# The order of TensorE's value matmuls in a software-pipelined neighbourhood attention

### What is the reference?

```python
def row_block(r):
    ...
    s_loc = jnp.einsum('bnqhd,binkhd->bhnqik', qr, kr) * scale + bias
    s_loc = jnp.where(mask, s_loc, -jnp.inf)
    s_ctx = jnp.einsum('bnqhd,bjhd->bhnqj', qr, kc) * scale
    s_all = jnp.concatenate([s_loc..., s_ctx], axis=-1)
    p = jax.nn.softmax(s_all, axis=-1)
    return jnp.einsum('bhnqik,binkhd->bnqhd', p_loc, vr) + jnp.einsum('bhnqj,bjhd->bnqhd', p_ctx, vc)
...
o_c = neighbourhood_attn(na_h(cq), na_h(ck), na_h(cv), na_h(ckc), na_h(cvc), rpb)
y_c = o_c.reshape(B, S, BR_W) * jax.nn.silu(cz)
...
y_cc = softmax_attn(na_h(cqc), na_h(ckc), na_h(cvc)).reshape(B, L, BR_W) * jax.nn.silu(czc)
```

### What was edited?

In the stream of TensorE `values` of a step is issued right behind `transposes` of the same step; before, the values of step s - 1 stood there, and the last step's came at the end. In the stream of VectorE `post` of a complete group is issued one step later than that group's last step; before, two steps later. No instruction is added or taken away, no buffer changes, and ScalarE's stream is as it was.

```diff
@@ pe_na
         for e in steps:
             if e["s"] + 2 < len(steps):
                 scores(steps[e["s"] + 2])
             transposes(e)
-            if e["s"]:
-                values(steps[e["s"] - 1])
-        values(steps[-1])
+            values(e)
@@ dve_na
         maxima(steps[0])
         maxima(steps[1])
+        late = None
         for e in steps:
             probs(e)
             if e["s"] + 2 < len(steps):
                 maxima(steps[e["s"] + 2])
-            if e["s"] >= 2 and steps[e["s"] - 2]["last"]:
-                post(steps[e["s"] - 2])
-        for e in steps[-2:]:
-            if e["last"]:
-                post(e)
+            if late:
+                post(late)
+            late = e if e["last"] else None
+        post(late)
```

### Where does the old version spend its time?

The page is one execution under the profiler, slowest core; times in us unless marked ns, Lnnn a source line. Parts: engine busy times, 40 slices in busy tenths (PEclk is TensorE's granted clock), DMA queues, the critical chain, the costliest instruction groups (busy, mean ns, idle before and its releaser), DMA issues.

```text
span 3272.8 us, 39408 instructions
## 1 busy us (share of the span) xinstructions
PE 3109.8 (95%) x15890; PEld 2496.3 (76%) x15890; DVE 1517.1 (46%) x2084; ACT 1193.2 (36%) x1926; POOL 72.8 (2%) x118
## 2 busy tenths in 40 slices
PE   7999999999999999989999699999999899989998
PEld 5778888777788878768887488868877688668666
DVE  4645445544545564482424532263345543542344
ACT  4334223434533442272333421262223533431342
POOL 1000000010000000000000000100000000000100
PEclk9999999999999999999999899999999999999999
DMA  4242332330422211102110021312121112011322
GB/s 169 97 147 103 109 123 90 117 139 14 149 96 90 102 66 58 46 17 71 39 65 20 1 74 49 106 38 73 39 71 46 42 64 84 20 69 66 110 68 77
DMA packets 41260, 247.26 MB, mean 76 GB/s; under 512 B 5481, under 2 KB 5489, under 8 KB 17313
## 3 DMA queue, kind: packets, MB, share of 16 engines
q1 hardware_dynamic: 30528, 204.30, 17.7%
q0 software_dynamic: 10592, 40.99, 3.7%
HBM read 241.07 MB, written 4.19 MB: 75 GB/s over the span
## 4 chain that ended last, share of the span: by engine, by line
PE 87%; DVE 6%; ACT 3%; issue 1%; DMA 1%; SPq 0%; DVEq 0%; ACTq 0%; POOLq 0%
PE PS L726 14%; PE PS L727 14%; PE PS L728 14%; PE PS L707 7%; PE PS L706 7%; PE PS L708 7%; PE PS L674 2%; PE PS L672 2%; PE PS L673 2%; PE PS L1111 1%; PE PS L1138 1%; DVE SMALL L2185 1%; PE PS L907 1%; DMA W<-in_w 1%; PE PS L1001 1%
## 5 line engine op out<-in xcount | busy, mean ns | idle before, releaser
L726 PE MATMUL PS<-HHX,WHX 128*128 128x512 f32 (+1 forms) x1600 | 564.5, 353 | 35.9 <-DVE WLM L2035 31.0
L727 PE MATMUL PS<-HL,WHX 128*128 128x512 f32 (+1 forms) x1600 | 565.2, 353 | 0.0
L1405 ACT ACTIVATE WHX<-W 128x2048 fp32r<-128x2048 f32 x108 | 186.1, 1723 | 612.2 <-DMA W<-in_w 390.5
L726 PEld LDWEIGHTS PS<-HHX,WHX 128*128 128x128 f32 x1600 | 306.7, 192 | 80.8 <-issue 33.0
L728 PE MATMUL PS<-HHX,WLX 128*128 128x512 f32 (+1 forms) x1024 | 354.2, 346 | 0.0
L727 PEld LDWEIGHTS PS<-HL,WHX 128*128 128x128 f32 x1600 | 305.3, 191 | 40.8
L2035 DVE TENSOR_TENSOR WLX<-W,WHX 128x2048 fp32r<-128x2048 f32 x60 | 137.5, 2292 | 373.8 <-ACT WHX L1405 373.7
L707 PE MATMUL PS<-HL,WH 128*128 128x512 f32 x672 | 265.4, 395 | 0.0
L706 PE MATMUL PS<-HH,WH 128*128 128x512 f32 x672 | 263.3, 392 | 0.0
L708 PE MATMUL PS<-HH,WL 128*128 128x512 f32 x672 | 261.7, 389 | 0.0
L2035 DVE TENSOR_TENSOR WL<-W,WH 128x2048 fp32r<-128x2048 f32 x68 | 155.9, 2292 | 221.5 <-ACT WH L1405 221.5
(11 more groups left out here) (451 smaller groups left out, 5905.5 us busy)
## 6 DMA issues: line engine op xcount, KB each, us to landing
W<-in_w SPq DMA_DIRECT2D x172, 1024.0 KB, 4.7
XC<-in_wm POOLq DMA_DIRECT2D x12, 1024.0 KB, 5.0
H<-in_wm POOLq DMA_DIRECT2D x12, 1024.0 KB, 5.7
W<-in_wb SPq DMA_DIRECT2D x24, 512.0 KB, 3.3
W<-in_w SPq DMA_DIRECT2D x8, 768.0 KB, 4.0
PR<-in_nbias POOLq DMA_DIRECT2D x12, 256.0 KB, 2.8
ARENA<-in_nbias POOLq DMA_DIRECT2D x12, 256.0 KB, 2.9
X<-in_x SPq DMA_DIRECT2D x2, 1024.0 KB, 6.4
```

The lines of the kernel that those rows point to most:

```text
L726: pe.matmul(dst, wh[:, s, c], hi[:, k, t0:t1], start=k == 0, stop=False)
L727: pe.matmul(dst, wh[:, s, c], lo[:, k, t0:t1], start=False, stop=False)
L1405: act.activation(dst[:, s, 0:n], W[:, s, 0:n], ACT.Copy).then_inc(wh_ready[s], 1)
```

### What were the times without the change?

| | before |
|---|---|
| median of 3 runs | 3274.26 us |
| the profiled execution: its own time, its span | 3274.6 us, 3272.8 us |
| granted TensorE clock, mean | 0.980 |
| PE busy in the span | 3109.8 us, 95% |
| DVE busy | 1517.1 us, 46% |
| ACT busy | 1193.2 us, 36% |

### What did the forecast say?

The prediction took TensorE to bound both attentions: 36 stalls of 0.75 us add 27 us, the drains give 6 us back, so +21 us (about 12 in layer 0, 9 in layer 1) to 3295.5 us, range 3289 to 3301 us.

### What happened to the run time?

Slower: a run takes 0.82% more time than it did.

| | before | changed |
|---|---|---|
| median | 3274.43 us (4 runs, 3273.87 to 3276.98) | 3300.54 us (4 runs, 3300.22 to 3304.2) |
| profiled execution: its own time, its span | 3274.6 us, 3272.8 us | 3300.97 us, 3299.3 us |
| granted TensorE clock, mean | 0.980 | 0.981 |
| PE busy | 3109.8 us | 3112.5 us |
| DVE busy, ACT busy | 1517.1 us, 1193.2 us | 1516.3 us, 1193.5 us |

The kernel is slower: ratio 1.0082, 95% interval 1.0065 to 1.0097, or 26 us. Each engine in the table is busy for as long as before within 3 us, so the time came in as waiting.

What follows compares the result with a forecast made beforehand.

Steps and rivals of the forecast that it cites:

- the time until the first bank is full and its copy starts: Between transposes and values: first bank full about 0.55 us after the transposes start, copy starting 0.03 us later.
- TensorE bounds the stage, and the copy of the transposed banks was hidden behind the scores of the next pair: Both attentions: TensorE groups follow without a gap; ScalarE's copy to NAT, hidden behind scores, moves onto TensorE's path.
- The stall in each step is 0.75 us, 27 us in all: Each of 36 steps: values start 0.55 + 0.03 + 1.08 + 0.11 = 1.77 us after the transposes instead of 1.02.
- The drain gives back 6 us: Last two steps of layer 0: gaps of 0.79, 0.94 and 1.23 us go, 2.96 us; layer 1 should drain alike.
- The clock stays at full: TensorE's clock should not fall, as it was 1.00 in a stretch with only 7.55 us of 11 busy.
- The earlier gate multiply on VectorE is off the path: VectorE's gate multiply, issued earlier by the change, is off the path; no time was counted for it.
- The other side, a copy that hides behind the transposes bank by bank, at 3268 us: Strongest counter-case: copies hide almost wholly behind the transposes, leaving only the shorter drain: 3274.3 - 6 = 3268 us.

### Why the time rose, and why the prediction came out short

The prediction said 3295.5 us, 21 us more; 26 us more were measured. Layer 0 gave 15.2 and layer 1 11.7 us of it, where 12 and 9 were forecast. Direction and mechanism hold, and one term was too small: the time until the first bank is full and its copy starts.

- **TensorE bounds the stage, and the copy of the transposed banks was hidden behind the scores of the next pair.** Right, and this is the main cause. With values right behind their own transposes, the copy lies between them on TensorE's path. TensorE started on values 1.94 us after the transposes instead of 1.02, and a steady step took 5.07 us instead of 4.15. With ScalarE copying each bank twice, the kernel took 65 us longer in the new order (one execution) and 14 in the old. With the scores put between transposes and values of a step, TensorE did not idle ahead of the values of a latent step, and the kernel took 3277.04 us, 4 us above the kernel before timed beside it. That order also shortened a latent step to 3.97 us, for a reason that no run isolates, so the 4 us are not the price of the same-step order alone.
- **The stall in each step is 0.75 us, 27 us in all.** This step failed. It was 0.92 us, 33 us in all. The sum had the first bank full at half of the group of transposes, 0.55 us, and the copy starting 0.03 us later, 0.58 us in all. The copy started 0.75 us after the first transpose: the bank was full after 0.67 us and the copy came 0.08 us behind. Half of a pipelined group's time is too early for its middle instruction to be through: a transpose takes 0.27 us while they follow each other every 0.11 us. Making the first bank's last transpose the seventh instead of the fourth moved the copy by 0.33 us, to 1.08, which leaves about 0.42 us that do not depend on the number. The 0.03 us holds for a copy behind value matmuls (before the change one began at 3133.74, when they had ended at 3133.71), and behind the transposes it was 0.08. The other two terms, 1.08 us for two copies and 0.11 us until the matmuls start, came out at 1.09 and 0.10.
- **The drain gives back 6 us.** Right. The gaps that went are 0.79, 0.94 and 1.23 us in layer 0 and 0.79, 0.79 and 1.23 us in layer 1, 5.8 us. So 33.1 - 5.8 = 27.3 us, where the two stages measure 26.9.
- **The clock stays at full.** Right: 1.00 with TensorE busy for 65.70 of 79.21 us. The reason given for it, one stretch with 7.55 us busy of 11 at full clock, was weak: with the copies doubled TensorE was busy for some 14 of 20 us, about the same share, and the granted clock in four such stretches of layer 0 was 0.84 to 0.93.
- **The earlier gate multiply on VectorE is off the path.** Right. With TensorE's part of the change alone, and VectorE in its old order, the kernel took 3300.02 us.
- **The other side, a copy that hides behind the transposes bank by bank, at 3268 us.** It did not come about: the first copy began 0.75 us after the transposes did, but the two took 1.09 us one behind the other, and the program lets no value matmul start before both copies are.

In "TensorE: Matmul & The Clock Gate" the Trainium skill describes how matmuls are pipelined, under "Step-by-step: what each phase is for" (NX overlap): the drain of one matmul overlaps the fill of the next, so a stream of them is spaced closer than the latency of one. By the formula of its section "Single matmul latency", given for bf16, a matmul of 128 columns at full clock would take (398 + 128) / 2.4 = 219 ns as an estimate. The trace agrees on the overlap, as the transposes start every 0.11 us, and has 273 ns for one float32 transpose, which is the figure to use.

### What carries over to other kernels?

When an engine's result goes through another engine before the first one uses it again, put independent work of the first between the two, and price a change of order by what stands in that place. Here the round trip through ScalarE is 1.94 us from the first transpose to the first value matmul. Before the change TensorE had other groups of 4.15 us to run behind a step's transposes, and they hid it; after the change only the transposes' own 1.02 us did, and 0.92 us came out as idle time in each step. Where a copy is let go in the middle of a pipelined group, add the duration of one whole instruction (0.27 us here) and the signal (0.08 us) to the pitches before it, and do not take the share of the group's time.

### What did the runs show of the hardware that was not expected?

- Idle time between TensorE's groups can cost more than itself. At 65.70 busy of 79.21 us the granted clock was 1.00; in four stretches with 13.16 to 14.29 busy of 20 us, with gaps of 2.10 us in each step, it was 0.84 to 0.93, single groups ran at about half speed (1.94 us instead of 1.09), and 65 us came of 45 us of added copying. The Trainium skill, in "TensorE: Matmul & The Clock Gate" under "What's actually happening", says that the throttled state is the default and that activity releases it; the traces agree in so far as the granted clock was lower where TensorE was less busy. The same was seen once at the start of a stage: after a wait of 1.92 us eight transposes took 1.97 us instead of 1.10, at a granted clock of 0.57 over 4 us.
- Value matmuls of 64 output partitions each, issued in turns for the two heads, seem to run side by side. Eight of them over 128 columns take 1.09 us, as do eight transposes of the full width, though the former show as 16 records in the trace and the latter as 8. The 16 start in pairs 0.04 us apart, a pair every 0.11 us, which is the distance from one transpose to the next.
